# A layer's feature projection by Strassen's block products, with the sums on GpSimd

**Trace summary.** The page is one execution under the profiler, slowest core; times in us unless marked ns, Lnnn a source line. Parts: engine busy times, 40 slices in busy tenths (PEclk is TensorE's granted clock), DMA queues, the critical chain, the costliest instruction groups (busy, mean ns, idle before and its releaser), DMA issues. The chain is left out here.

```text
span 1909.5 us, 16214 instructions
## 1 busy us (share of the span) xinstructions
PE 1767.4 (93%) x6026; PEld 883.0 (46%) x6026; DVE 611.2 (32%) x978; ACT 291.0 (15%) x559; POOL 119.5 (6%) x118
## 2 busy tenths in 40 slices
PE   7999999999988888999889999973999999999995
PEld 4555444444455555444345565553434444444442
DVE  2222199962246665000144333326131000001000
ACT  2221102111011354000111112110001111011110
POOL 1000000000000000000000000001221111111111
PEclk9999999999989899999899999985999999999998
DMA  5010101110031310400200000017799999999983
GB/s 209 22 45 1 55 33 44 33 33 33 13 130 45 142 58 1 157 22 22 88 11 34 23 22 22 22 44 288 289 367 392 403 408 401 400 397 396 400 337 101
DMA packets 43339, 283.94 MB, mean 149 GB/s; under 512 B 6827, under 2 KB 7355, under 8 KB 30594
## 3 DMA queue, kind: packets, MB, share of 16 engines
q1 hardware_dynamic: 32386, 257.59, 33.8%
q0 software_dynamic: 10880, 25.37, 4.8%
HBM read 267.62 MB, written 23.70 MB: 153 GB/s over the span
## 5 line engine op out<-in xcount | busy, mean ns | idle before, releaser
L1835 PE MATMUL psum<-arena 128*128 128x512 f32 (+1 forms) x1024 | 340.7, 599 | 1.3 <-DVE arena L1891 1.3
L406 PE MATMUL psum<-arena 128*128 128x512 f32 x704 | 302.9, 592 | 1.6 <-PEq L158 1.6
L1292 PE MATMUL psum<-arena 128*128 128x512 f32 x512 | 227.3, 599 | 5.0 <-DVE arena L1379 2.8
L1835 PEld LDWEIGHTS psum<-arena 128*128 128x128 f32 (+1 forms) x1024 | 133.2, 165 | 186.2 <-issue 184.5
L406 PEld LDWEIGHTS psum<-arena 128*128 128x128 f32 x704 | 133.6, 190 | 169.2 <-issue 169.2
L260 PE MATMUL psum<-arena 128*128 128x512 f32 x384 | 168.4, 598 | 1.3 <-DVE arena L296 1.3
L1148 PE MATMUL psum<-arena 128*128 128x512 f32 x384 | 165.0, 592 | 1.6 <-DVEq L104 1.6
L1292 PEld LDWEIGHTS psum<-arena 128*128 128x128 f32 x512 | 96.5, 192 | 118.5 <-issue 112.4
L501 DVE SCALAR_TENSOR_TENSOR arena<-arena 128x1024 f32<-128x1024 f32 x90 | 115.6, 1284 | 7.3 <-issue 0.4
L1148 PEld LDWEIGHTS psum<-arena 128*128 128x128 f32 x384 | 72.9, 190 | 93.1 <-issue 93.1
L260 PEld LDWEIGHTS psum<-arena 128*128 128x128 f32 x384 | 72.6, 191 | 91.6 <-issue 89.9
(11 more groups left out here) (255 smaller groups left out, 1499.6 us busy)
## 6 DMA issues: line engine op xcount, KB each, us to landing
arena<-w_gu SPq DMA_DIRECT2D x64, 2048.0 KB, 15.8
arena<-w_down SPq DMA_DIRECT2D x32, 2048.0 KB, 16.7
arena<-w_feat SPq DMA_DIRECT2D x22, 512.0 KB, 3.3
arena<-x SPq DMA_DIRECT2D x16, 512.0 KB, 3.5
arena<-ca_wkv SPq DMA_DIRECT2D x8, 1024.0 KB, 7.3
arena<-w_out SPq DMA_DIRECT2D x1, 6144.0 KB, 18.4
arena<-ca_wq POOLq DMA_DIRECT2D x2, 2048.0 KB, 14.4
arena<-ca_wo POOLq DMA_DIRECT2D x1, 4096.0 KB, 13.3
```

The source lines that it names most:

```text
L406: ins = pe.matmul(e.PS[:, 2 * j + h, :], W[j][:, k, :], HT[:, k, 512 * h:512 * h + 512], start=k == 0, stop=k == KD - 1)
L1292: ins = pe.matmul(out[:, 512 * h:512 * h + 512], src[:, k, :], w[h][:, k, :], start=k == 0, stop=k == KD - 1)
L1835: ins = pe.matmul(out, XT[p][:, k, 0:tokens_], WGU[x % 3][:, k, c * EH:(c + 1) * EH], start=k == 0, stop=k == KD - 1)
```

**Old kernel.**

| | us |
|---|---|
| median of 3 runs | 1911.06 (1910.05 to 1911.14) |
| profiled execution, its own time | 1911.19 |
| its span in the trace | 1909.5 |
| TensorE busy | 1767.4 (93%) |
| VectorE busy | 611.2 (32%) |
| ScalarE busy | 291.0 (15%) |
| GpSimd busy | 119.5 (6%) |

**Computes.**

```python
def hybrid_mixer(h, ...):                      # h = rms_norm(x)
    proj = h @ w_in
    (z, xbc, dt_raw, sc_b, sc_c, sc_h, q, k, v, cf_a, cf_g) = split_last(proj, IN_SIZES)
    xbc = jax.nn.silu(causal_dwconv(xbc, ssd_conv_w, ssd_conv_b))          # 4 taps
    ...
    y_sc = sc_b * causal_dwconv(sc_c * sc_h, sc_conv_w)                    # 3 taps
    y_att = dilated_attention(q, k, v, attn_q_norm, attn_k_norm)
    u = causal_dwconv(cf_a * jax.nn.sigmoid(cf_g), cf_conv_w, cf_conv_b)   # 31 taps
    y_cf = jax.nn.silu(layer_norm(u, cf_ln_g, cf_ln_b))
    return jnp.concatenate([y_ssd, y_sc, y_att, y_cf], axis=-1) @ w_out
```

**Modification.** The 22 feature tiles are taken as 11 pairs. A pair is a product of a 256 x 1024 matrix of weights with a 1024 x 1024 matrix of tokens, each cut into quarters. In place of 8 block products of quarters it takes 7 (Strassen's scheme in Winograd's form), each 4 matmuls of 128x512, with PSUM banks used in turn, six of them. GpSimd makes the sums: four of the weights' quarters per pair, 128x512 each; seven of the products, 128x512 each, after ScalarE has copied each product to SBUF; and, once, in `phase_tokens`, four per token tile for the last four tiles. The room for the sums of the tokens is that of Q, K and V, so these go to DRAM tile by tile in `phase_tokens` and come back by one transfer in `phase_ssd`. The order of the taps between the feature tiles changes, `sigmoid` becomes a pass of its own, and the wait for `conv_done` stands ahead of pair 8 of 0 to 10.

```diff
+def weight_sums(g, w, t1, t2):
+    g.tensor_tensor(t1, w[:, 1], w[:, 0], ALU.subtract)
+    g.drain()
+    g.tensor_tensor(t2, w[:, 3], t1, ALU.subtract)
+    g.tensor_tensor(w[:, 1], w[:, 3], w[:, 1], ALU.subtract)
 def phase_tokens(nc, e):
...
+    KH = KD // 2
+    e.S1, e.S2, e.S4 = (A(AT_QT + KH * 512 * n, KH, 512) for n in range(3))
+    QK = [A(AT_V + 2 * GW * p, 2, GT, P) for p in (0, 1)]
...
-    e.W_feat = [A(ARENA - D * (j + 1), KD, P) for j in range(3)]
-    e.feat_ld = e.sems("feat_ld", "w_ld0 w_ld1 w_ld2")
+    at_w = ARENA - 3 * D
+    e.W_feat = [A(at_w, 4, KH * P).rearrange("p q (k n) -> p q k n", n=P), A(AT_V, 4, KH * P).rearrange("p q (k n) -> p q k n", n=P)]
+    e.T1, e.T2 = A(AT_V + 2 * D, KH, P), A(AT_V + 2 * D + KH * P, KH, P)
+    e.T4, e.G5 = A(at_w + 2 * D, KH, P), A(at_w + 2 * D + KH * P, 512)
+    e.feat_ld = e.sems("feat_ld", "w_ld0 w_ld1")
...
-            with sp.Fori(1, half) as i:
-                for p in (0, 1):
-                    t = 2 * i + p
-                    sp.wait_ge(S.h_ready, done(t - 2))
-                    sp.dma_start(X[p], e.d.x[ds(t * P, P), :]).then_inc(x_ld[p], 16)
+            for t in range(NT):
+                p = t % 2
+                if t + 2 < NT:
+                    sp.wait_ge(S.h_ready, done(t))
+                    sp.dma_start(X[p], e.d.x[(t + 2) * P:(t + 3) * P, :]).then_inc(x_ld[p], 16)
+                sp.wait_ge(S.v_ready, done(t))
+                sp.dma_start(d_v[:, t, :], VS[p]).then_inc(v_st[p], 16)
+                sp.wait_ge(S.qk_done, done(t))
+                sp.dma_start(d_qk[:, :, t * P:(t + 1) * P], QK[p].rearrange("p a c s -> p (a c) s")).then_inc(qk_st[p], 16)
             sp.wait_ge(S.tab_init, 4)
...
+            def sums(at_):
+                lo, hi, s = ds(at_, P), ds(at_ + 512, P), ds(at_, P)
+                A11, A12, A21, A22 = HT[:, 0:KH, lo], HT[:, KH:KD, lo], HT[:, 0:KH, hi], HT[:, KH:KD, hi]
+                g.drain()
+                g.tensor_tensor(e.S1[:, :, s], A21, A22, ALU.add)
+                g.drain()
+                g.tensor_tensor(e.S2[:, :, s], e.S1[:, :, s], A11, ALU.subtract)
+                g.tensor_tensor(A21, A11, A21, ALU.subtract)
+                g.drain()
+                g.tensor_tensor(e.S4[:, :, s], A12, e.S2[:, :, s], ALU.subtract)
+            with g.Fori(0, half // 2) as i:
                 for p in (0, 1):
+                    copy(i, p)
+            with g.Fori(half // 2, half - 1) as i:
+                for p in (0, 1):
+                    sums(copy(i, p))
+            g.wait_ge(e.feat_ld[0], 16)
+            weight_sums(g, e.W_feat[0], e.T1, e.T2)
+            g.drain()
+            g.tensor_tensor(e.T4, e.W_feat[0][:, 2], e.T2, ALU.subtract)
+            g.drain()
+            g.sem_inc(e.feat_sums, 2)
+            for p in (0, 1):
+                sums(copy(half - 1, p))
...
-                act.activation(cut(V, t), Y[p][:, 2 * GW:3 * GW], ACT.Copy)
+                act.wait_ge(v_st[p], 16 * i + 16)
+                act.activation(VS[p], Y[p][:, 2 * GW:3 * GW], ACT.Copy).then_inc(S.v_ready, 1)
...
-                for n, (T, g) in enumerate(((QT, "att_q"), (KT, "att_k"))):
-                    ins = v.tensor_scalar(T[:, :, ds(t * P, P)], PQK[:, n * GW:(n + 1) * GW].rearrange("p (k n) -> p k n", n=P),
+                v.wait_ge(qk_st[p], 16 * i + 16)
+                for n, g in enumerate(("att_q", "att_k")):
+                    ins = v.tensor_scalar(QK[p][:, n], PQK[:, n * GW:(n + 1) * GW].rearrange("p (k n) -> p k n", n=P),
                                           e.pcol(g, 1), None, ALU.mult)
                 ins.then_inc(S.qk_done, 1)
...
+    N_X, N_S = GT, GT + 3
+    DEST = [(AS, EG)] * GT + [(pad(XR[0]), pad(XR[1]))] * 3 \
+        + [(pad(XR[0]), AS), (XR[1][:, 0:SEQ], XR[0][:, 0:SEQ]), (XR[1][:, 0:SEQ], AS), (XR[0][:, 0:SEQ], XR[1][:, 0:SEQ]), (AS, XR[0][:, 0:SEQ])]
...
+    P1, P6, P7, P5, P2, P4, P3 = range(7)
+    BANKS = 6
-            for p in (0, 1):
-                sp.dma_start(X[p], e.d.mem[p * P:(p + 1) * P, :]).then_inc(S.x_ld, 16)
+            sp.wait_ge(e.qkv.qk_st0, 16 * (NT // 2) + 16)
+            sp.wait_ge(e.qkv.qk_st1, 16 * (NT // 2) + 16)
+            sp.wait_ge(e.qkv.v_st0, 16 * (NT // 2) + 16)
+            sp.wait_ge(e.qkv.v_st1, 16 * (NT // 2) + 16)
+            for m in range(1, NPAIR):
+                if m >= 2:
+                    sp.wait_ge(S.f_psum, 7 * (m - 1))
+                sp.dma_start(W[m % 2].rearrange("p q k n -> p (q k n)"), e.d.w_feat[m]).then_inc(w_ld[m % 2], 16)
+                if m == 1:
+                    for p in (0, 1):
+                        sp.dma_start(X[p], e.d.mem[p * P:(p + 1) * P, :]).then_inc(S.x_ld, 16)
...
+            for m in range(NPAIR):
+                (a1, a2), (b1, b2) = ((quarter(t, 0), quarter(t, 1)) for t in DEST[m])
+                g.wait_ge(S.f_evac, 7 * m + P6 + 1)
+                add(G6, G6, a1)
+                g.drain()
+                g.wait_ge(S.f_evac, 7 * m + P7 + 1)
+                add(a2, b2, G6)
+                g.drain()
+                g.wait_ge(S.f_evac, 7 * m + P5 + 1)
+                add(b2, a2, G5).then_inc(S.fin, 1)
+                add(G6, G6, G5).then_inc(S.u_done, 1)
+                if m + 1 < NPAIR:
+                    w = W[(m + 1) % 2]
+                    g.wait_ge(S.f_psum, 7 * m + P5 + 1)
+                    g.wait_ge(w_ld[(m + 1) % 2], 16 * ((m + 1) // 2) + 16)
+                    weight_sums(g, w, T1, T2)
+                    g.drain()
+                    g.sem_inc(sums, 1)
+                g.wait_ge(S.f_evac, 7 * m + P2 + 1)
+                add(a1, a1, b1).then_inc(S.u_done, 1)
+                g.wait_ge(S.f_evac, 7 * m + P4 + 1)
+                add(a2, a2, G5).then_inc(S.fin, 1)
+                if m + 1 < NPAIR:
+                    g.tensor_tensor(T4, w[:, 2], T2, ALU.subtract).then_inc(sums, 1)
+                g.drain()
+                g.wait_ge(S.f_evac, 7 * m + P3 + 1)
+                add(b1, b1, G6).then_inc(S.fin, 1)
+                g.drain()
...
-            def tile(n):
-                j = n % 3
-                pe.wait_ge(w_ld[j], 16 * (n // 3) + 16)
-                if n >= 3:
-                    if n - 3 >= N_S and (n - 3 - N_S) % 3 == 2:
-                        pe.wait_ge(S.sc_done, (n - 3 - N_S) // 3 + 1)
-                    else:
-                        pe.wait_ge(S.f_evac, copied(n - 3))
-                for h in range(2):
-                    for k in range(KD):
-                        ins = pe.matmul(e.PS[:, 2 * j + h, :], W[j][:, k, :], HT[:, k, 512 * h:512 * h + 512], start=k == 0, stop=k == KD - 1)
+            lo, hi = slice(0, HALF), slice(HALF, SEQ)
+            def product(m, n, w, x):
+                i = 7 * m + n
+                if i >= BANKS:
+                    pe.wait_ge(S.f_evac, i - BANKS + 1)
+                for k in range(KH):
+                    ins = pe.matmul(e.PS[:, i % BANKS, :], w[:, k, :], x[:, k, :], start=k == 0, stop=k == KH - 1)
                 ins.then_inc(S.f_psum, 1)
+            def pair(m, before_p4=None):
+                w = W[m % 2]
+                pe.wait_ge(w_ld[m % 2], 16 * (m // 2) + 16)
+                product(m, P1, w[:, 0], HT[:, 0:KH, lo])
+                pe.wait_ge(sums, 2 * m + 1)
+                product(m, P6, T2, e.S2)
+                product(m, P7, w[:, 1], HT[:, 0:KH, hi])
+                product(m, P5, T1, e.S1)
+                product(m, P2, w[:, 2], HT[:, KH:KD, lo])
+                if before_p4:
+                    before_p4()
+                pe.wait_ge(sums, 2 * m + 2)
+                product(m, P4, T4, HT[:, KH:KD, hi])
+                product(m, P3, w[:, 3], e.S4)
...
+            for m in range(NPAIR):
+                if m == NPAIR - 3:
                     pe.wait_ge(S.conv_done, 1)
                     channel_sums(U2, S.mu_psum)
-                if n == N_S + 2:
+                if m == NPAIR - 2:
                     pe.wait_ge(S.sq_ready, 1)
                     channel_sums(SQ, S.var_psum)
...
+                if m == NPAIR - 1:
+                    memory_transposed(0)
+                    pair(m, lambda: memory_transposed(1))
+                else:
+                    pair(m)
...
-            def evac(n, out, func=ACT.Copy):
-                act.wait_ge(S.f_psum, n + 1)
-                act.activation(out, e.pair(n % 3), func).then_inc(S.f_evac, 1)
-            def silu(m):
-                act.wait_ge(S.acc_ready, m + 1)
-                act.activation(XBC[:, m, :], AC[m % 2], ACT.Silu).then_inc(S.silu_done, 1)
+            def out(m, n, to):
+                i = 7 * m + n
+                act.wait_ge(S.f_psum, i + 1)
+                act.activation(to, e.PS[:, i % BANKS, :], ACT.Copy).then_inc(S.f_evac, 1)
...
+            def first_out(m):
+                out(m, P1, DEST[m][0][:, 0:HALF])
+                if m >= 1:
+                    act.wait_ge(S.fin, 3 * m)
+                out(m, P6, G6)
+            def middle_out(m):
```

(178 more changed lines are left out.)

80 lines of the change are left out of this document (46 added, 34 removed).

**Forecast.** TensorE bounds the feature phase before; VectorE decides after. Saving 37.9 us less about 4 of tail gives -34; +80 of hold-up makes +46, taken as +41 for gaps: 1952 us, range 1874 to 1975.

**After the run.** The edit cost 1.3% of the run time.

| | before | after |
|---|---|---|
| median, us | 1910.55 (4 runs) | 1937.12 (4 runs) |
| profiled execution, its span | 1909.5 | 1934.5 |
| TensorE busy | 1767.4 (93%) | 1744.1 (90%) |
| VectorE busy | 611.2 (32%) | 677.4 (35%) |
| GpSimd busy | 119.5 (6%) | 356.8 (18%) |

The change makes the kernel slower: the ratio is 1.0133, with a 95% interval of 1.0115 to 1.0151; the medians lie some 27 us apart.

What follows compares the result with a forecast made beforehand.

Steps and rivals of the forecast that it cites:

- What is saved on TensorE: Feature phase: the change takes away 88 records, 56 in place of 64 per pair, at 0.430 us each: 37.9 us.
- That VectorE decides: Before conv_done VectorE works nearly without a pause; the wait stays at 193 us, so anything that slows it goes to the end.
- The 5.7 us in the prediction's sum: VectorE before conv_done: listed as 115.6 + 27.0 + 5.7 us for 93 taps, the 4-tap convolutions and three gates.
- some ten more: VectorE before conv_done: about ten us of further work, added to 115.6 + 27.0 + 5.7 us.
- Taking turns: Feature phase: GpSimd's sums hold up VectorE's two-input taps by 80 us, likelier than not; otherwise 34 us are kept, 1877 us.
- The size of the hold-up: Seven pairs beside VectorE: 11 GpSimd sums per pair, 11.4 us a pair, some 80 us in all.
- Where TensorE waits: Ahead of pair 8, at conv_done: TensorE waits for the taps, held up by 80 us.
- Q, K and V through DRAM: Storing Q, K and V to DRAM and back costs next to nothing, the queues being mostly idle.
- The tail: Behind the feature phase's last matmul: a copy, a sum and a product, about 4 us off the saving.
- the deduction for gaps: Some GpSimd sums fall into gaps of VectorE, so the forecast loss goes from +46 to +41 us.

**Why the prediction was right, and which of its terms missed.**

The main cause: VectorE's taps (the 90 multiply-and-add steps of the 31-tap convolution) and GpSimd's sums, both of two inputs from SBUF, hold each other up; the convolution so ended 60 us later, which is more than the 37.9 us of matmuls saved. With the convolution's running sum moved to PSUM, so that a tap reads one input from SBUF, and nothing else changed, the changed kernel took 1882.1 us in place of 1937.1 us. That is 55 us, twice the loss, and below the 1910.6 us of the kernel before. In the kernel before the same edit brought nothing (1.0015, 0.9996 to 1.0033). In the other direction, 116 sums that nobody waits for, laid beside the kernel before, made it 47 us slower, and only 8 us slower with the running sum in PSUM as well.

Point by point:

- **What is saved on TensorE.** The prediction took 88 records of 0.430 us, 37.9 us. All 88 are gone, and at full clock a pair of feature tiles took the 24.2 us that 56 records give. Right.
- **That VectorE decides.** The prediction said that the convolution's end stood at the same 193 us into the phase as before, so that any delay of VectorE goes to the end. Right: VectorE ended it 60 us later, 253.7 us into the phase in place of 193.4. The operations on its way account for that: the 90 taps took 171.3 in place of 115.6 us, the 4-tap convolution 30.4 in place of 27.0, the gates 4.6 in place of 3.7. With -37.9 us for the matmuls, +2.8 us for the channel sums behind the wait and +1.4 us behind the last matmul, this gives the 26.7 us by which the feature phase grew. (The 5.7 us in the prediction's sum, named there beside the gates, are the one-input operations of the 4-tap convolution, which took the same 5.7 us after; the gates were among its "some ten more".)
- **Taking turns.** The prediction took the two engines to exclude each other while they work on two-input operations. No row of the trace before showed the two engines together, so this was a bet at about two to one. The runs show it: a tap took 1.28 us alone and 2.13 us beside sums, a sum 1.26 us alone and 2.24 us beside taps, while taps with the running sum in PSUM took 1.287 to 1.292 us, all 87. Where the sum went to and fro, the 45 taps with two inputs from SBUF had a median of 1.97 us and the 45 between them, which wrote SBUF and read their second input from PSUM, took 1.279 to 1.282 us. By this, a tap's second input from SBUF collides and its write does not. The prediction spoke of operations with two inputs; operations of one input that read and write SBUF (`tensor_scalar`) were held up too beside the sums that nobody waits for (1350 ns in place of 752 in the 3-tap convolution, all three). What sets these apart from the taps with the sum in PSUM was not tested.
- **What the Trainium skill says of it.** "SBUF — State Buffer", section "Who interferes with whom", says that a VectorE instruction with two SBUF inputs contends with a GpSimd instruction that reads SBUF, and that one with at most one SBUF input, outside the two-port modes, does not. The taps agree in both halves (2.13 and 1.29 us). It also says that the loser is fully blocked for the whole instruction; in series a tap and a sum would be 1.28 + 1.26 = 2.54 us, and here the pair took about 2.2 us, so a part of each did overlap.
- **The size of the hold-up.** This is the term that missed. The prediction took 11 sums of 1.04 us in each of seven pairs, 77 sums and 80 us. About 75 sums ran between VectorE's first gate and the convolution's end, and VectorE lost 60 us, 0.8 us a sum. The two errors pull in opposite ways: a sum took 1.26 us alone, longer than the copy from which it was sized, and it delays a tap by 0.85 us rather than by its whole length.
- **Where TensorE waits.** The prediction put all the waiting at the convolution's end. Only 13.4 us of it stand there; 28.3 us are waits for the sums of the next pair's weights, which GpSimd made late because VectorE holds it up too, and 4.2 us for a copy by ScalarE. All but 4.9 us of these 45.9 us vanished with the running sum in PSUM, GpSimd's program being the same. The place of the waits did not change the time: as long as VectorE ends last, a wait for the sums only shortens the one for the convolution.
- **The clock.** The prediction had no term for it. In two stretches of 30 us with the longer waits in them or just ahead of them the mean granted clock was 0.80 and 0.77 of full speed, and in the one behind the last long wait 1.00 (the levels are 1.2 and 2.4 GHz); the phase's records took 18.5 us longer than at full clock. With the waits gone this was 5 us. But 15.7 of the 18.5 us lie ahead of the convolution's end, where TensorE would otherwise have waited for VectorE that much longer; only the 2.8 us of the channel sums behind it add to the time.
- **Q, K and V through DRAM.** "Next to nothing" missed 3.8 us. TensorE is nowhere seen to wait for these transfers themselves, but they stand in the one queue of the token phase, and the store of the routing table now went out behind the last tile's keys; the next phase waits for it. With that store moved up, the gap ahead of the feature phase fell from 5.9 to 2.1 us.
- **The tail.** The prediction took 4 us for a copy, a sum and a product behind the last matmul; it cost 1.4 us.

The prediction came out at +41 us and the kernel lost some 27 us. Most of the difference is the hold-up, 75 us after the deduction for gaps against a measured 60 us; the tail, 2.6 us too large, and the channel sums' 2.8 us, which were not in it, cancel, which is luck, and so do, nearly, the 3.4 us of a later start and the 5 us that came back behind the phase. The range of 1874 to 1975 us held both outcomes, with the engines in each other's way and without; what the runs confirm is the mechanism on which the 1952 us rested.

**What to carry to other kernels.**

Before work is moved to an idle GpSimd, look at what VectorE does in the same stretch: if it runs back to back on operations with two inputs from SBUF and something waits for it, a 128x512 sum of GpSimd can cost it most of a microsecond, whether or not anybody needs the sum: here 60 us for some 75 sums, and 43 us for some 70 idle ones. Keeping one operand in PSUM, here a running sum in two idle banks, took the taps' collision away and turned a loss of 27 us into a gain of 28 us, for some 2 us of VectorE's time. And read a loss from the engine that ends last: TensorE's waits of 45.9 us and 15.7 us of slower matmuls ahead of the convolution's end were one delay, that of VectorE, and not a second cost beside it.

**What the runs showed of the hardware that was not expected.**

- The collision slows both sides by nearly the same time, 0.85 us on a tap and 0.98 us on a sum, and the two together take less (2.2 us) than one behind the other (2.54 us).
- A tap that reads and writes PSUM took 1.288 us, no less than one in SBUF alone (1.284 us). I had expected 1.22 us, from another operation with one input in PSUM; why that one is shorter was not tested. The convolution's first tap, `tensor_scalar` with one input from SBUF, took 1.347 us into PSUM and 0.811 us into SBUF, with GpSimd idle in both.
- `tensor_scalar` of 1024 elements from SBUF to SBUF, one input, took 1.350 us beside GpSimd's sums and 0.752 us without them (three of three).
- GpSimd's sum of 512 elements took 1.26 us, more than its copy of 1024 elements (1.04 us).
